# More homes for raw weight chunks, and the down chunks' low parts on GpSimd, in a decoder layer step

**Profiler page.** One profiled execution on the slowest core, in us unless ns is written; L12 is line 12 of the kernel. 1 busy time (PEld: TensorE's weight loads), 2 busy tenths in 40 slices (PEclk: granted clock), 3 DMA queues, 4 the chain that ended last, 5 costly groups with the idle time before them and its releaser, 6 DMA issues.

```text
span 643.8 us, 8712 instructions; the slowest of 8 cores (638.5 to 643.8 us)
## 1 busy us (share of the span) xinstructions
PE 631.5 (98%) x3576; PEld 510.6 (79%) x3576; DVE 397.6 (62%) x532; ACT 283.6 (44%) x344; POOL 178.0 (28%) x88
## 2 busy tenths in 40 slices
PE   9989999999999999999999999999999999999995
PEld 8778888888888888888889999999996656555562
DVE  4694342426262626263654499866768798988775
ACT  6732121131222212121211663584486778877664
POOL 0173535256363535354442510010410000000000
PEclk9999999999999999999999999999999999999999
DMA  7732222494313131313231122362499999999990
GB/s 187 228 104 93 92 105 81 149 317 172 131 66 130 67 130 66 125 72 116 80 106 49 70 106 96 121 208 75 147 303 273 318 343 331 350 347 345 319 326 20
DMA packets 20803, 108.83 MB, mean 169 GB/s; under 512 B 3584, under 2 KB 6658, under 8 KB 8666
## 3 DMA queue, kind: packets, MB, share of 16 engines
q1 hardware_dynamic: 19836, 105.50, 49.1%
q0 software_dynamic: 640, 2.10, 1.0%
q10 hardware_dynamic: 288, 0.68, 0.4%
HBM read 107.32 MB, written 0.95 MB: 168 GB/s over the span
## 4 chain that ended last, share of the span: by engine, by line
PE 78%; DMA 11%; DVE 7%; SPq 2%; ACT 1%; DVEq 1%; issue 0%; ACTq 0%
PE bank L1475 24%; PE bank L1477 24%; PE bank L1476 24%; DVE w_lo L994 5%; DMA raw_last<-w_stream 5%; DMA raw_late<-w_stream 4%; DMA raw<-w_stream 2%; SPq L508 1%; SPq L511 1%; PE bank L1716 1%; PE bank L1601 1%; DVE rinv L1037 1%; ACT w_hi L645 0%; PE bank L1667 0%; DVEq L985 0%
## 5 line engine op out<-in xcount | busy, mean ns | idle before, releaser
L578 POOL TENSOR_TENSOR w_lo<-raw,w_hi 128x1024 fp32r<-128x1024 f32 x64 | 159.0, 2506 | 196.8 <-ACT w_hi L635 196.8
L1475 PE MATMUL bank<-u_hi,w_hi 128*128 128x512 f32 (+2 forms) x464 | 166.9, 360 | 1.9 <-DVE sg L1044 1.8
L1477 PE MATMUL bank<-u_hi,w_lo 128*128 128x512 f32 (+2 forms) x464 | 166.1, 358 | 0.0
L1476 PE MATMUL bank<-u_lo,w_hi 128*128 128x512 f32 (+2 forms) x464 | 166.0, 358 | 0.0
L635 ACT ACTIVATE w_hi<-raw 128x2048 fp32r<-128x2048 f32 x34 | 65.3, 1921 | 186.5 <-PE bank L1477 119.9
L994 DVE TENSOR_TENSOR w_lo<-raw,w_hi 128x1024 fp32r<-128x1024 f32 x88 | 103.2, 1217 | 16.9 <-ACT w_hi L645 12.2
L645 ACT ACTIVATE w_hi<-raw 128x1024 fp32r<-128x1024 f32 x88 | 88.1, 1055 | 36.2 <-PE bank L1477 24.4
L1475 PEld LDWEIGHTS bank<-u_hi,w_hi 128*128 128x128 f32 x464 | 87.6, 189 | 15.9 <-issue 2.7
L1477 PEld LDWEIGHTS bank<-u_hi,w_lo 128*128 128x128 f32 x464 | 87.6, 189 | 12.6
L1476 PEld LDWEIGHTS bank<-u_lo,w_hi 128*128 128x128 f32 x464 | 87.6, 189 | 12.5
L1475 PE MATMUL bank<-hid_hi,w_hi 128*128 128x512 f32 (+1 forms) x192 | 71.4, 372 | 0.0
(11 more groups left out here) (260 smaller groups left out, 889.0 us busy)
## 6 DMA issues: line engine op xcount, KB each, us to landing
raw<-w_stream SPq DMA_DIRECT2D x78, 1024.0 KB, 10.3
raw_lane<-w_stream SPq DMA_DIRECT2D x5, 1024.0 KB, 18.6
raw_value<-w_stream SPq DMA_DIRECT2D x4, 1024.0 KB, 22.7
raw_late<-w_stream SPq DMA_DIRECT2D x3, 1024.0 KB, 25.1
raw_last<-w_stream SPq DMA_DIRECT2D x3, 1024.0 KB, 24.7
h<-x_t SPq DMA_DIRECT2D x3, 512.0 KB, 9.0
raw<-w_stream SPq DMA_DIRECT2D x6, 256.0 KB, 10.2
raw_once<-w_stream SPq DMA_DIRECT2D x1, 1024.0 KB, 10.1
```

The source lines that it names most:

```text
L578: done = pool.tensor_tensor(w_lo[:, i % HL, cols], w_raw(STREAM[i])[:, cols], w_hi[:, i % HL, cols].bitcast(F32), ALU.subtract)
L1475: pe.matmul(out, a_hi, x_hi, start=first, stop=False)
L1476: pe.matmul(out, a_hi, x_lo, start=False, stop=False)
L1477: return pe.matmul(out, a_lo, x_hi, start=False, stop=last)
```

**Timings so far.**

- time, median of 3 runs: 645.77 us
- profiled execution: its time / its span: 645.62 us / 643.8 us
- PE / DVE / ACT / POOL busy, share of span: 98% / 62% / 44% / 28%
- HBM read: 107.32 MB, 168 GB/s over the span
- last load of a chunk lands: 624.6 us

**Task.**

```python
def _half_ffn(h, g_pre, g_post, w_gate, w_up, w_down):
    u = _rms(h, g_pre)
    f = (jax.nn.silu(u @ w_gate) * (u @ w_up)) @ w_down
    return h + 0.5 * _rms(f, g_post)

def _merge(h, oa, ob, ga, gb, p_a, p_b, w_o, g_post):
    ...
    m = jax.nn.sigmoid(ga) * ya + jax.nn.sigmoid(gb) * yb
    return h + _rms(m @ w_o, g_post)

hp = _half_ffn(hp, *ffn1)
qa, ka, va, qb, kb, vb, ga, gb = _split_in(_rms(hp, g_mix_pre[layer]), w_in[layer])
oA = ...   # dilated window attention, 3 groups of 4 heads
oB = ...   # stick-breaking attention, 8 heads
hp = _merge(hp, oa, ob, ga, gb, *out_w)
hp = _half_ffn(hp, *ffn2)
```

**Modification.** The raw homes are placed anew: 11 in place of 10. `raw_wide` joins behind qa0, `raw_row` and the lane home behind qa2, the value home behind pb1 as before, the late home behind G0; g1 no longer has a home used once. The gain rows share `fo` in place of a tensor of their own, loaded in two halves, and the stores of vb have a semaphore of their own. `apply_b(3)` comes right after the first of the three qa products. All D chunks' low parts are made by GpSimd, half by half, and counted by `d_low`. Of chunk u2 the first half's low part is made by VectorE, and its high part is made ahead of a table load.

```diff
-RAWS = 10
-JOINS = {"va1": [(6, "va0_1")], "qa0": [(7, "va2")], "pb1": [(8, "so_b")], "G1": [(6, "wo_1"), (9, "wo_1")]}
-ONCE = "g1"
+RAWS = 11
+JOINS = {"qa0": [(9, "va0_1")], "qa2": [(7, "va2"), (10, "bo3")], "pb1": [(8, "so_b")], "G0": [(6, "wo_1")]}
...
-            if i >= TAIL0:
-                eng.wait_ge(low_made, 2 * (i - TAIL0) + 2)
+            if chunk[0] == "D":
+                eng.wait_ge(d_low, int(chunk[1:]) + 1)
+            elif i >= TAIL0:
+                others = sum(name[0] == "D" for name in STREAM[TAIL0:i])
+                eng.wait_ge(low_made, 2 * (i - TAIL0 - others) + 2)
...
+            return {6: raw_late, 7: raw_lane, 8: raw_value, 9: raw_wide, 10: raw_row}[slot][:]
...
+                if result == "bo3":
+
+                    sp.wait_ge(v_stored, 3 * 16)
...
-            loads("g1", "g7")
+            for out, src in own_rows(vb_o, v_b, BLOCKS - 1):
+                sp.dma_start(out, src).then_inc(v_stored, 16)
+            sp.dma_start(kb_t, kb_o[:]).then_inc(stored, 16)
+            loads("g1", "pa")
...
-            load(AT["g7"])
-
-            wait_read(sp, "bo3")
+
...
-            sp.wait_ge(stored, 10 * 16)
-            sp.dma_start(gain_rows[:], gain_rows_in).then_inc(gain_rows_ready, 16)
-            for n in range(AT["pb1"], len(STREAM)):
+            sp.wait_ge(stored, 7 * 16)
+            sp.dma_start(fo[:], gain_rows_in[:, 0, :]).then_inc(gain_rows_ready, 16)
+            loads("pb1", "G5")
+
+            sp.wait_ge(ho_made, 2)
+            sp.dma_start(fo[:], gain_rows_in[:, 1, :]).then_inc(gain_rows_ready, 16)
+            for n in range(AT["G5"], len(STREAM)):
                 load(n)
...
             pool.wait_ge(x_acc, KD)
-            for i in range(PIECED, AT["kb0"]):
+            lo(PIECED, (1,))
+            for i in range(PIECED + 1, AT["kb0"]):
                 lo(i)
...
+            for n in range(BLK):
+                i = AT[f"D{n}"]
+                for part in range(2):
+                    cols = slice(part * CH // 2, (part + 1) * CH // 2)
+                    pool.wait_ge(hi_made, TAIL0 - PIECED + 2 * (i - TAIL0) + part + 1)
+                    done = pool.tensor_tensor(w_lo[:, i % HL, cols], w_raw(f"D{n}")[:, cols],
+                                              w_hi[:, i % HL, cols].bitcast(F32), ALU.subtract)
+                done.then_inc(d_low, 1)
...
-            act.activation(stat[:, 1:2], eps[:, 0:1], ACT.Sqrt)
             hi(PIECED)
+            act.activation(stat[:, 1:2], eps[:, 0:1], ACT.Sqrt)
...
             def low(c, halves=range(2)):
 
+                if c[0] == "D":
+                    return
...
+            dve.wait_ge(hi_made, 1)
+            cols = slice(0, CH // 2)
+            dve.tensor_tensor(w_lo[:, PIECED % HL, cols], w_raw(STREAM[PIECED])[:, cols],
+                              w_hi[:, PIECED % HL, cols].bitcast(F32), ALU.subtract).then_inc(half_low, 1)
...
-            dve.wait_ge(gain_rows_ready, 16)
...
-                dve.tensor_tensor(fo[:, part_of(r)], bank_of(results[r])[0:M, :], gain_rows[:, site, part_of(r)],
-                                  ALU.mult).then_inc(read_of(results[r]), 1)
+                dve.wait_ge(gain_rows_ready, 16 * (site + 1))
+                dve.tensor_tensor(fo[:, part_of(r)], bank_of(results[r])[0:M, :], fo[:, part_of(r)], ALU.mult).then_inc(read_of(results[r]), 1)
...
                     turn_queries(f"qat{g - 1}", f"qa{g - 1}", g - 1)
-            apply_b(3)
+                else:
+                    apply_b(3)
```

More of the change, by code:

```diff
@@ L127, in _places @@
         freed += [(s, None, r) for s, r in JOINS.get(name, [])]
-        if name != ONCE:
-            freed.append((slot, name, None))
+        freed.append((slot, name, None))
     return at, behind
@@ L134 @@
 RAW_LOADS = [RAW_AT[:n + 1].count(slot) - (slot < PIECED) for n, slot in enumerate(RAW_AT)]
-assert RAW_AT[AT[ONCE]] == 6 and RAW_AT[:AT["G1"]].count(6) == 1
 UNENDED = [c for c in TAIL if c in ("pb0", "wo0", "wo1", "wo2") or (c[0] == "g" and int(c[1:]) % 2 == 0)
@@ L266, in step_program @@
     w_t = att("w_t", [P, 2, N])
+    att.at = scratch_at + 4 * 3168
     b_scratch_end = att.at
@@ L283, in step_program @@
     raw_late = Placed(nc, u_at + 4 * CH)("raw_late", [P, CH])
+    p_t = Placed(nc, tail.at)("p_t", [P, 2, KEYS])
     bias_a = tail("bias_a", [P, 2, KEYS])
@@ L287, in step_program @@
     p_at = tail.at
-    raw_once = Placed(nc, p_at)("raw_once", [P, CH])
-    p_t = tail("p_t", [P, 2, KEYS])
+    raw_wide = tail("raw_wide", [P, CH])
     m_tok = tail("m_tok", [M, D])
     o_b_hi = tail("o_b_hi", [P, HP, M], F32R)
-    raw_last = Placed(nc, p_at + 4 * D)("raw_last", [P, CH])
-    assert tail.at <= perm.at and p_at + 4 * D + 4 * CH <= perm.at
+    assert tail.at <= perm.at
     after = Placed(nc, sc_at)
@@ L298, in step_program @@
     assert after.at <= p_at
-    h_o = Placed(nc, p_at)("h_o", [M, D])
     after = Placed(nc, h_at)
@@ L305, in step_program @@
     raw_lane = after("raw_lane", [P, CH])
+    h_o = Placed(nc, after.at)("h_o", [M, D])
     ux_hi = after("ux_hi", [P, KD, M], F32R)
@@ L323, in step_program @@
     raw_value = Placed(nc, early)("raw_value", [P, CH])
-    gain_rows = after("gain_rows", [M, 2, D])
+    raw_row = after("raw_row", [P, CH])
     u2 = Placed(nc, after.at)("u2", [P, KD, M])
@@ L343, in step_program @@
     hid_tok = after("hid_tok", [M, 2, N])
+    after.at = b_scratch_end - 4 * D
     fo = after("fo", [M, D])
@@ L375, in step_program @@
         a_max, a_exp, a_prob = sem("a_max"), sem("a_exp"), sem("a_prob")
-        low_made = sem("low_made")
+        low_made, d_low = sem("low_made"), sem("d_low")
         whole_low, half_low = sem("whole_low"), sem("half_low")
@@ L392, in step_program @@
         y_made = sem("y_made")
-        stored = sem("stored")
+        stored, v_stored = sem("stored"), sem("v_stored")
         block = ctx.enter_context(nc.Block())
@@ L437, in wait_low @@
             elif i < TAIL0:
+                if i == PIECED:
+                    eng.wait_ge(half_low, 1)
                 eng.wait_ge(lo_made, i - PIECED + 1 - len(WHOLE) * (i > AT[WHOLE[-1]]))
-            if i >= TAIL0:
-                eng.wait_ge(low_made, 2 * (i - TAIL0) + 2)
+            if chunk[0] == "D":
[3 more added lines that the diff above has]
+                eng.wait_ge(low_made, 2 * (i - TAIL0 - others) + 2)
         def wait_top(eng, chunk):
@@ L465, in w_raw @@
                 return raw[:, slot, :]
-            if slot == 6:
-                return raw_once[:] if chunk == ONCE else raw_late[:]
-            return {7: raw_lane, 8: raw_value, 9: raw_last}[slot][:]
+            return {6: raw_late, 7: raw_lane, 8: raw_value, 9: raw_wide, 10: raw_row}[slot][:]
         def wait_raw(eng, chunk):
@@ L534, in _ @@
             wait_read(sp, "kb_3")
-            for out, src in (*own_rows(vb_o, v_b, BLOCKS - 1), (kb_t, kb_o[:])):
-                sp.dma_start(out, src).then_inc(stored, 16)
-            loads("g1", "g7")
+            for out, src in own_rows(vb_o, v_b, BLOCKS - 1):
+                sp.dma_start(out, src).then_inc(v_stored, 16)
+            sp.dma_start(kb_t, kb_o[:]).then_inc(stored, 16)
+            loads("g1", "pa")
             wait_read(sp, "va0_1")
@@ L568, in _, with lo @@
                 sp.dma_start(y_o[:, r * N:(r + 1) * N], fo[:, r * N:(r + 1) * N]).then_inc(stored, 16)
-            sp.wait_ge(stored, 12 * 16)
+            sp.wait_ge(v_stored, 3 * 16)
+            sp.wait_ge(stored, 9 * 16)
         @block.gpsimd
         def _(pool):
-            def lo(i):
+            def lo(i, halves=range(2)):
                 pool.wait_ge(hi_made, i - PIECED + 1)
-                for part in range(2):
+                for part in halves:
                     cols = slice(part * CH // 2, (part + 1) * CH // 2)
@@ L579, in lo @@
                                               w_hi[:, i % HL, cols].bitcast(F32), ALU.subtract)
-                    if i == PIECED and part == 0:
-                        done.then_inc(half_low, 1)
                 done.then_inc(lo_made, 1)
             pool.wait_ge(x_acc, KD)
-            for i in range(PIECED, AT["kb0"]):
+            lo(PIECED, (1,))
+            for i in range(PIECED + 1, AT["kb0"]):
                 lo(i)
@@ L683, in _ @@
                     square_x(k0, k1)
+            hi(PIECED)
             act.activation(stat[:, 1:2], eps[:, 0:1], ACT.Sqrt)
-            hi(PIECED)
             take_root("sum_x", root[:])
```

**After the run.** New time over old: 1.0374, so slower.

The kernel after takes 669.81 us (668.04 to 673.06) against 645.38 us: ratio 1.0374, 95% interval 1.0348 to 1.0399, slower by about 24 us. 660 us had been forecast, with a range up to 669. In some executions the cores of one die show a lower granted clock and the time is some per cent longer; every ratio is of the executions without this, and where too few of them are left a time stands without one.

The account below looks back on a forecast made before the run. The prediction took TensorE as the limit in the second feed-forward, transfers just behind. Losses of 14 and about 4 us, less 3 us won back and 1 us at u2, gave +14 us: 660 us, range 649 to 669.

Parts of the forecast that it names:

- TensorE as the limit there: From the second feed-forward's first weights (about 541 us) to the end: TensorE limits, busy 33.50 of 35 us, transfers just behind.
- The pair's timing: Pair of down chunks, second feed-forward: low parts ready at 5.9 and about 11.9 us; TensorE wants the second at 8.7.
- 3.5 us lost per pair: Second feed-forward: TensorE's wait for each pair's second low part, 14 us for four pairs.
- The two engines run one after the other: VectorE and GpSimd subtractions never run together; in the first feed-forward 0.69 us becomes 2.90, the GpSimd pair 5.22.
- 3 us won back by the homes: Second feed-forward: more homes, filled earlier, put about two chunks ahead; TensorE wins back only its idle time, some 3 us.
- 18 us of waits: Second feed-forward: TensorE's loss to late low parts, 14 us for four pairs and about 4 us for the last three chunks.
- 1 us won at u2: At chunk u2 of the first feed-forward: the change there was counted as a gain of 1 us.
- The clock after a stop: No term in the prediction, which counted TensorE's waits in the second feed-forward by their length, 3.5 us per pair.
- The sum: Whole kernel: 14 us for four pairs, about 4 us for the last chunks, less 3 and 1 us: +14 us.

**Why the direction was right and the size too small.**

**The main cause.** A down chunk's low part takes GpSimd 4.8 us alone, and two in series take 10.4 us. They stand behind a ring of three buffers, which from the start of the pair's high part leaves 8.4 us (three chunks of TensorE's work) until TensorE wants the second chunk. So TensorE stops for about 3 us at each pair and for 4.8 us at the last three down chunks, 16.4 us in all. As the only change to the old kernel, low parts on GpSimd cost 19.4 us (ratio 1.0301). From the normed rows to the last low part the second feed-forward takes 110.6 to 110.7 us with them on cores whose clock held, 91.6 us with all low parts on VectorE (and the new homes), and 96.3 with only every second down chunk on GpSimd.

**Where the forecast failed.** Two terms: the clock behind a stop, which was not in the sum and cost up to 5.9 us on a core, and the new order at u2 (a chunk of the first feed-forward), priced as a gain of 1 us and measured as a loss of about 4.6. The steps one by one:

**TensorE as the limit there: right.** With the new homes but all low parts on VectorE, TensorE was busy in 35.00 of 35 us from 590 to 625 us, and the kernel took 642.0 us, 3.5 us less than before; the transfers' lead gave back only TensorE's idle time.

**The pair's timing: right.** The forecast put the second chunk's low part 11.9 us after the pair's high part could start. In the trace the high part starts at 604.24 us and TensorE takes up the second chunk at 615.94, 11.7 us later. 3.5 us lost per pair had been forecast; a round of six chunks takes 20.25 us, and 16.9 with all low parts on VectorE, so 3.4.

**The two engines run one after the other: right, but a small part.** VectorE's two pieces go from 2.36 to 5.73 us where they meet GpSimd's, and GpSimd's from 4.77 to 5.69. With VectorE's piece held back until GpSimd was done the second feed-forward fell by 3.0 us only, from 110.7 to 107.7, on cores whose clock held. The Trainium skill ("SBUF — State Buffer", the section "SBUF: two separate sides") says that a GpSimd instruction that reads SBUF and a VectorE instruction with two SBUF inputs exclude each other for a whole instruction; the traces agree, in both directions. What costs here is mainly GpSimd's own 2.4 us a piece, twice VectorE's 1.22.

**3 us won back by the homes: right in the sum, but not by the homes.** The forecast took 18 us of waits from a TensorE that never lacks data (18.9 measured, 110.5 against 91.6 us) and gave back some 3 us that the old kernel lost to data. The second feed-forward indeed grows only from 95.4 us (the slowest core before) to 110.7, by 15.3. But the new homes don't earn it: with the low parts late, TensorE waits for them in place of data, and the old homes reach 110.6 us too. The ratios are 1.0301 with the old homes and 1.0303 with the new ones (u2's split as before). The 3.5 us that the homes win alone vanish.

**1 us won at u2: wrong in sign.** With u2's high part ahead of the table load, the load of 1.28 us moves from ScalarE's idle time into the chain to the root of the sum of squares: the root starts 3.4 us after the high part instead of 1.8. Putting u2 back alone brought the ratio to the kernel before from 1.0374 to 1.0303, about 4.6 us; the two intervals leave that uncertain by some 2.4 us either way. Part of it is the later root, part the clock behind TensorE's stop there, 0.72 from 30 to 40 us on the slowest core where it was 1.00; how much each gives was not measured.

**The clock after a stop: left out.** The sum priced a stop by its length. After some stops of 2.7 to 3.1 us TensorE's products run 0.43 us apart for some time instead of 0.23. The second feed-forward then takes up to 116.6 us instead of 110.7, and since the slowest of eight cores counts, a fall on any one of them is paid. With harmless products put into the waits all eight cores took 110.4 to 110.5 us. The Trainium skill ("TensorE: Matmul & The Clock Gate", "What's actually happening") gives the same two speeds and ties them to how busy the array has been lately; the traces agree (0.43 and 0.23 us a product, and no fall with the waits filled).

**The sum.** 14 us were forecast, 24 measured. Waits and homes together were put at 15, and 15.3 were measured where the clock held. The rest is the clock, put at nothing and worth about 4 us (an estimate: 19.4 with the low parts alone on GpSimd, less 15.3), and u2, put at a gain of 1 and measured at a loss of about 4.6. The two fall on different cores: two cores of the kernel after span 666.2 us, one of which began the second feed-forward on time (at 537.8 us) and took 116.6 us for it, while the other began at 542.3 and took 112.1. A core whose clock held up to the last products spans 661.5 us.

What stays open: which stop makes the clock fall. On one core of the kernel after it fell behind a stop of 2.74 us at 574 us and not behind one of 2.68 us at 636 us. With stops of 1.7 to 1.8 us at the down chunks no core's clock fell there, but early in the kernel it fell behind a stop of 2.0 us on one core and held behind one of 2.8 us on another, so the length alone doesn't decide. No run has both the filled waits and u2 as before.

**What to carry to other kernels.**

Moving work to an idle engine helps only if each piece is ready within the time that the buffers leave; compare the latency of consecutive pieces on the slower engine with that time, not its busy share. Gains of two parts, measured apart, don't add where both act on the same engine's waits. Price a stop of TensorE by the clock behind it too, and leave a table load where its engine is idle anyway.

**What the hardware showed that had not been expected.**

Cores that run the same program with the same stops differ by up to 6 us in the second feed-forward (110.7 to 116.6 us), only by whether the clock fell behind a stop. Ten small products in each long wait of a pair, 2.39 us of work, made them agree to within 0.1 us. Shortening those waits from 2.7 to 1.8 us did so too (107.6 to 107.7 us).
